# Layer 0 residual of a two-layer decoder trunk: from ScalarE and GpSimd to two fused VectorE passes per half block

### What is the reference?

```python
x = _layernorm(x, ln_in_g, ln_in_b)
for l in range(2):
    h = einsum('bsd,dc->bsc', x, w_in[l]) + b_in[l]
    q, k, v, g_a, u_b, v_b, g_b, r_a, r_b = _split_cols(h)
    y_a = _swa_sinks(q, k, v, sinks[l]) * silu(g_a)           # window 128
    y_b = _chunked_sgu(gelu(u_b), gelu(v_b), ...) * silu(g_b)  # chunks of 128
    merged = sigmoid(r_a) * (y_a @ p_a[l]) + sigmoid(r_b) * (y_b @ p_b[l])
    out = merged @ w_out[l] + b_out[l]
    x = _layernorm(ALPHA * x + out, ln_g[l], ln_b[l])
# _layernorm(x, g, b) = (x - mean) * rsqrt(var + eps) * g + b, float32
```

### What was edited?

For stages 2 and later, the ScalarE normalisation and the four GpSimd operations of a block are replaced by `half(j, h)`: on each 512-column half of block `j`, VectorE computes (x - mean) * g and then (that) * rstd + b, in place. The eight halves are hung at `gb` 1, 2, 3, at `q` 0 to 3 and at `pa` 7, where the four blocks stood at `gb` 1 and 3, `ga` 1 and `pb` 1. The loads stay at `u` 1, 2, 3 and `gb` 0. Stages 0 and 1 keep the old form.

```diff
         if s < 2:
             at = (("r", 15), ("pb", 1), ("pb", 3), ("pb", 5))
-        else:
-            at = (("gb", 1), ("gb", 3), ("ga", 1), ("pb", 1))
+            for j in range(4):
+                hook(hooks, at[j], (lambda j: lambda: (app(j), ln_gb(buf, j, 0)))(j))
+            return
+
+        def half(j, h):
+            key, c = ("xres", buf, j), slice(h * 512, (h + 1) * 512)
+            d = xres[:, buf, j, c]
+            stt(d, d, mv[k][:, j, 0:1], ALU.subtract, gb[:, 0, c], ALU.mult, (key, ("mv", k, j), ("gb", 0)), (key,))
+            stt(d, d, sm[k][:, 1, j:j + 1], ALU.mult, gb[:, 1, c], ALU.add, (key, ("sm1", k, j & ~1), ("gb", 1)),
+                (key,))
+
         for j in range(4):
-            if s > 1:
-                hook(hooks, (("u", 1), ("u", 2), ("u", 3), ("gb", 0))[j], (lambda j: lambda: load(j))(j))
-            hook(hooks, at[j], (lambda j: lambda: (app(j), ln_gb(buf, j, 0)))(j))
+            hook(hooks, (("u", 1), ("u", 2), ("u", 3), ("gb", 0))[j], (lambda j: lambda: load(j))(j))
+        at = (("gb", 1), ("gb", 2), ("gb", 3), ("q", 0), ("q", 1), ("q", 2), ("q", 3), ("pa", 7))
+        for i in range(8):
+            hook(hooks, at[i], (lambda i: lambda: half(i // 2, i % 2))(i))
```

### Where does the old version spend its time?

One profiled execution on the slowest core, in us unless ns is written; L12 is line 12 of the kernel. 1 busy time (PEld: TensorE's weight loads), 2 busy tenths in 40 slices (PEclk: granted clock), 3 DMA queues, 4 the chain that ended last, 5 costly groups with the idle time before them and its releaser, 6 DMA issues.

```text
span 3515.2 us, 61330 instructions; the slowest of 8 cores (3510.4 to 3515.2 us)
## 1 busy us (share of the span) xinstructions
PE 3373.9 (96%) x17968; PEld 1596.2 (45%) x18320; DVE 2316.0 (66%) x4993; ACT 1812.7 (52%) x4059; POOL 1389.9 (40%) x1274
## 2 busy tenths in 40 slices
PE   5999999999999999999999999999999999999997
PEld 2444444444444444444444444444444444444443
DVE  3575766666766667666676666666766667667667
ACT  3455454554554655545555545555455544565543
POOL 1243254423444325442355423453225533254343
PEclk9999999999999999999999999999999999999999
DMA  9868863534544445544465344653445534455342
GB/s 183 207 176 175 227 206 136 171 142 168 186 155 145 150 162 192 168 145 145 154 193 186 134 143 150 192 186 138 151 147 177 192 138 160 142 173 191 138 140 107
DMA packets 97095, 577.77 MB, mean 164 GB/s; under 512 B 11010, under 2 KB 11266, under 8 KB 41348
## 3 DMA queue, kind: packets, MB, share of 16 engines
q1 hardware_dynamic: 92020, 545.04, 45.9%
q0 software_dynamic: 4032, 28.31, 5.2%
q10 hardware_dynamic: 720, 0.46, 0.0%
HBM read 540.22 MB, written 61.87 MB: 171 GB/s over the span
## 4 chain that ended last, share of the span: by engine, by line
PE 91%; DVE 4%; issue 2%; ACT 1%; DMA 1%; POOL 0%; DVEq 0%; SPq 0%; ACTq 0%; POOLq 0%
PE ps L248 87%; PE ps L497 2%; PE ps L899 2%; DVE gbT L259 1%; DVE nmx L866 1%; DMA ring<-wpk 1%; DVE tRa L269 1%; DVE ps L863 1%; ACT xT L256 0%; DVE sm_i L269 0%; ACT Pq L873 0%; DMA xres<-x 0%; POOL xres L259 0%; DVE xres L269 0%; DVE st L461 0%
## 5 line engine op out<-in xcount | busy, mean ns | idle before, releaser
L248 PE MATMUL ps<-xT,ring 128*128 128x512 bf16 x7831 | 1828.2, 381 | 14.9 <-DVE tRa L269 2.9
L248 PEld LDWEIGHTS ps<-xT,ring 128*128 128x128 bf16 x8016 | 776.3, 98 | 926.4 <-issue 49.5
L259 POOL TENSOR_TENSOR xres<-xres,gb 128x512 f32<-128x512 f32 x762 | 988.0, 1300 | 198.2 <-ACT xres L256 114.8
L259 POOL TENSOR_TENSOR Pq<-Pq,rcp 128x512 bf16<-128x512 bf16 x256 | 261.3, 1041 | 1017.2 <-DVE rcp L886 823.9
L873 ACT ACTIVATE Pq<-ps,nmx 128x128 bf16<-128x128 f32 x1024 | 370.5, 374 | 320.0 <-DVE nmx L269 316.6
L248 PE MATMUL ps<-ring,tRb 128*128 128x512 bf16 x1953 | 435.2, 380 | 7.6 <-DVE tRb L259 2.3
L248 PEld LDWEIGHTS ps<-ring,tRb 128*128 128x128 bf16 x2016 | 196.2, 98 | 237.4 <-issue 12.3
L256 ACT ACTIVATE xres<-xres,sm_p 128x1024 f32<-128x1024 f32 (+1 forms) x129 | 155.6, 1218 | 254.4 <-DVE sm_p L269 251.4
L248 PE MATMUL ps<-ring,xT 128*128 128x128 bf16 (+1 forms) x1920 | 285.4, 299 | 0.0
L259 POOL TENSOR_TENSOR sm_p<-sm_p,neghalf 128x2 f32<-128x2 f32 (+1 forms) x66 | 45.6, 691 | 584.7 <-DVE sm_p L263 575.4
L269 DVE SCALAR_TENSOR_TENSOR tRa<-tRa,ps 128x512 bf16<-128x512 bf16 x256 | 174.3, 681 | 122.7 <-PE ps L248 122.5
(11 more groups left out here) (119 smaller groups left out, 3794.7 us busy)
## 6 DMA issues: line engine op xcount, KB each, us to landing
ring<-ws SPq DMA_DIRECT2D x376, 1024.0 KB, 5.4
xres<-x SPq DMA_DIRECT2D x64, 512.0 KB, 8.3
y<-xres SPq DMA_DIRECT2D x60, 512.0 KB, 7.9
stg<-x SPq DMA_DIRECT2D x56, 512.0 KB, 6.8
ring<-wpk POOLq DMA_DIRECT2D x18, 1024.0 KB, 18.2
ws<-ring SPq DMA_DIRECT2D x18, 1024.0 KB, 15.1
ring<-ws SPq DMA_DIRECT2D x29, 512.0 KB, 3.6
gb<-wpk POOLq DMA_DIRECT2D x3, 1024.0 KB, 12.7
```

Source lines behind the costliest of these rows:

```text
L248: P.add("pe", lambda e: e.matmul(out, lhsT, rhs, start=start, stop=stop), reads, writes)
L259: P.add(eng, lambda e: e.tensor_tensor(out=out, in0=in0, in1=in1, op=op), reads, writes)
```

### What were the times without the change?

| | before |
|---|---|
| time, median of 3 runs (lowest to highest) | 3522.72 us (3521.12 to 3744.69) |
| the profiled execution | 3516.74 us, span of the slowest core 3515.2 us |
| spans of the eight cores | 3510.4 to 3515.2 us |
| granted TensorE clock | 0.993 to 0.994 of full speed |
| TensorE busy | 3373.9 us (96%) |
| VectorE busy | 2316.0 us (66%) |
| ScalarE busy | 1812.7 us (52%) |
| GpSimd busy | 1389.9 us (40%) |

### Faster or slower?

The kernel needs nearly the same time, 0.26% less.

| | before | after |
|---|---|---|
| time, median of 21 runs each | 3522.67 us | 3511.75 us |
| lowest | 3516.24 us | 3507.40 us |
| ratio after / before (95% interval) | | 0.9974 (0.9966 to 0.9982) |
| spans of the eight cores, mean | 3513.4 us | 3505.3 us |
| TensorE busy | 3373.9 us | 3372.5 us |

0.26% is 9 us: a small gain, clear of noise. The page after has its busy and chain lines as follows (the answer to the earlier trace rows).

The account below looks back on a forecast made before the run. TensorE was taken to bound the kernel, busy 3373.9 of 3515.2 us. New waiting of 0 to 14 us stood against 0 to 15 us of maxima's waits saved, giving 3519 us, between 3500 and 3542.

Parts of the forecast that it names:

- the kernel would barely move: Whole kernel: likeliest no difference that matters, 3519 us; chance 0.94 of staying within 2%.
- the range: Whole kernel: forecast time between 3500 and 3542 us.
- the gain at 15 us at most: Start of attention: 0 to 15 us saved of TensorE's waits behind VectorE's row maxima.
- the cost at 14 at most: VectorE's added passes: 0 to 1 us of new waiting a stage, 0 to 14 us in all.
- TensorE's two largest waits: Between 400 and 3300 us: 24.9 us behind VectorE's row maxima, 7.8 behind the merge; at most some 30 us to give back.
- freeing GpSimd buys nothing by itself: 14 of 32 stages: 284 us of GpSimd operations removed, but GpSimd doesn't bound the kernel, so this itself buys nothing.
- a part repayment: Beside gate_B: VectorE's products seem longer while GpSimd runs (two took 2.42 us, one takes 0.42); shortening partly repays the passes.
- the six passes beside gate_B nearly fit: Beside gate_B: six VectorE passes nearly fit where VectorE waited 5.14, 1.28 and 1.28 us for ScalarE.
- the tight place: The merge, 1.1 us a block on VectorE, with two passes behind its last sum, was called the tight place.
- The strongest way that it named to the other side: GpSimd stretches the fused passes (1.7 us); merge some 6 us late in 14 stages: 84 us, about 3605 us.

### Why was the prediction right, and where its sum was wrong?

The measured outcome, 9 us or 0.26% faster, is the difference of two effects five times its size. Taking the residual away from GpSimd and ScalarE is worth 53 us: with no residual work at all the kernel took 3466.25 us, against 3519.67 us of the kernel before. Nearly all of that is GpSimd: with its operations alone left out, 3472.81 us; with ScalarE's passes alone left out, 3509.13 us. Doing the residual on VectorE costs 44 us of it again, 37 of them through the three half blocks (six passes) beside gate_B, the region just ahead of gate_A and attention: with those left out, the changed kernel took 3475.17 us. Both effects act at one place, the start of attention: there TensorE must wait with the fourth score until VectorE, late from the gates' products, and ScalarE have worked off the first.

That the kernel would barely move was right, and so was the range. But that was luck: the prediction put the gain at 15 us at most and the cost at 14 at most, they measured 53 and 44 us, and the two errors cancelled. The terms one by one:

- The prediction capped what can be given back at some 30 us, from TensorE's two largest waits, and expected at most 15 us back, from the waits behind VectorE's row maxima at the start of attention. The removal measured 53 us. The waits that went were more rows than two (37 us, some of them booked to ScalarE's exponentials and to the transposes), and behind most waits of 2 to 3.5 us the clock stands at half for 3.4 us, in which TensorE looks busy. In the kernel before, that took 11.7 us a core. Busy time at half clock is lost time that a table of waits does not show.
- It said that freeing GpSimd buys nothing by itself. That is the step that failed most: GpSimd was off the chain of waits, yet it lengthened VectorE's products of u and silu(gate_B) from a mean of 425 to one of 1250 ns where the two overlapped, and VectorE's lateness is what TensorE waits for. The prediction saw the lengthened products and called them a part repayment; they were the main gain (47 us with GpSimd's operations alone left out).
- It said that the six passes beside gate_B nearly fit, counting 5.14, 1.28 and 1.28 us of VectorE's idle time. They cost 37 us. The 5.14 us and the first 1.28 us lie ahead of the place where the passes were hung in: VectorE works in program order, and the first pass stands behind the second of the four products that these waits belong to. The other 1.28 us went away with the change itself: it was the time that ScalarE's own residual pass took ahead of that result, and without this pass the wait is 0.15 us. In the changed kernel without the six passes, stage 8 on core 0, VectorE has 1.0 us of idle time between the second product and the last gate product (0.15, 0.15, 0.17 and 0.54), for 4.5 us of passes (six of 0.75 us). The other 3.5 us are pushed through gate_A into the start of attention: TensorE waits 1.13 us for a bank of the gating product, and the last gate product ends 4.5 us after the first score's matmul starts, where it ends 2.2 us after without those passes.
- It called the merge of the two branches the tight place, for 0 to 14 us. The ten passes beside q and behind the merge sum cost some 7 us, and TensorE's waits behind the merge went from 7.8 to 8.3 us: right in size, but not the place that matters.
- The strongest way that it named to the other side, passes stretched by GpSimd, does occur: beside q some lasted 1.57 us, as in this row of VectorE's timeline on core 0 of the changed kernel:

```profile
1007.22 1.57 DVE L269 SCALAR_TENSOR_TENSOR xres<-xres,mv_i,gb 128x512 f32<-128x512 f32 x1
```

On that core 35 of 224 passes overlapped a GpSimd operation. It stayed small, because most passes ran while GpSimd had nothing to do.

Moving the three half blocks out of gate_B into the router region, all 16 passes kept, gave 3478.84 us in a single execution, about 33 us less than the changed kernel's median. So the amount of work on VectorE was affordable, and the place was not.

What stays open: that GpSimd lengthens VectorE's products is read from overlap in the trace and from the runs with and without its operations. No run kept GpSimd busy without reading the same memory.

### What carries over to other kernels?

Idle time of an in-order engine counts as room only behind the instruction after which the new work stands, and only until the next deadline; find that deadline (here the first score of attention) and ask what is queued ahead of it. An engine that is off the critical path can still stretch another engine's instructions, so compare an operation's mean with its minimum before saying that freeing the engine buys nothing. A wait of the bounding engine can cost more than its length: look at the granted clock in the microseconds behind it.

### What did the runs show of the hardware?

Waits of 2.0 to 2.1 us at the start of attention were already followed by 3.4 us at half clock: on core 0 of the changed kernel in five of seven such stages (between 500 and 3440 us), on the eight cores in 41 of 56, on core 3 in only two of seven. Behind the waits of 3.2 to 3.5 us of the kernel before it was 49 of 56. So the length of a wait alone did not decide it. With ScalarE's passes alone left out, three of 40 such stretches lasted 6.8 us. In the three kernels in which these waits were nearly gone (without the residual's work, without GpSimd's operations, and the changed kernel without the six passes beside gate_B), the clock did not fall once between 483 and 3440 us. The Trainium skill, "TensorE: Matmul & The Clock Gate", Part 1, says that the ratio is set by how busy the array has been recently; the rows agree in so far as each fall on core 0 of the changed kernel stands right behind such a wait.

On the four cores of the second die alone, the changed kernel also had eight or nine stretches at a clock between half and full, with no idle time of TensorE ahead of them. Core 4, two neighbouring stretches:

```profile
1039.00:1046.50 7.50, 7.50 (x37) 3.41 (x35) 5.00 (x11) 4.37 (x7) 7.07 (x7) 1.00 1.03 322
1046.50:1049.90 3.40, 3.40 (x15) 1.41 (x14) 1.92 (x4) 3.38 (x5) 0.85 (x2) 0.81 0.85 296
```

By their length and clock they took about 8 us from each of these cores, which is why the second die lost 16.7 to 19.1 us to the clock and the first 3.4 to 8.5; some 4 of the 12.6 us in the table's mean are theirs. The profiled execution of no other kernel of this study had them, and their cause was not tested.
